# Two activation tensors trade places with a weight buffer and small constants in SBUF

## The chip, the cores and the metric

One core of a Trainium2 chip runs the whole program. The metric is the device time of one execution in microseconds. The kernel before takes 2365.14 us, the median of 3 runs (2362.75 to 2365.38). About 0.2% is what a measurement of this kernel can tell from no change.

## What is computed

A two-layer network after a first block, for 256 latent tokens and 256 context tokens of width 1024, all in float32. The first block has gated linear attention, a spatial gating unit, and an expert layer (PEER) of 16384 single-neuron experts. The second block has two layers of mixed attention and a SwiGLU FFN; in layer 0 the context tokens run through the layer too. Cut to what matters here:

```python
u = expert_down[ii]                                   # PEER, 128 tiles of 128 experts
a = jax.nn.gelu(jnp.einsum('pd,ped->pe', xx, u), approximate=False)
return jnp.einsum('pe,ped->pd', gg * a, expert_up[ii])

def _swiglu(h, w_gate, w_up, w_down):                 # FFN, 22 tiles of 128 hidden channels
    return (jax.nn.silu(h @ w_gate) * (h @ w_up)) @ w_down
```

## The kernel before

Each float32 factor of a large matmul is split into a high and a low part of type float32r, and the product is three matmuls: high by high, high by low, low by high (`pairs`). Activations are turned so that channels lie on partitions, and kept in two split pairs of tensors: HH and HL for the latent stream, HCH and HCL for the context stream (2048 words per partition each). Weights come from memory in chunks of 128 by 1024 words into RAW, a ring of 4 slots. ScalarE copies a chunk's high part into SPL (L814 is its activation), VectorE subtracts for the low part (L1177 its subtraction). SPL is a ring of 3 slots of 2048 words, high part first. SyncE issues each load when the slot's last reader is done (L672).

TensorE reads these in three ways (L1816 is the line of `mm`):
- `feat` loads 128 by 128 words of SPL as the fixed operand and streams 256 columns of HH, HL (or HCH, HCL); 24 matmuls a chunk. It serves queries and keys, the expert layer's first product (`pd`, `pe`) and the FFN's first product (`fh`).
- `tok` loads 128 by 128 words of HH or HL (HCH, HCL) and streams 256 columns of SPL; 24 matmuls a chunk. It serves most input and output projections.
- `second_product` loads 128 by 128 words of WHL, which holds the split hidden activations in three slots of 512 words, and streams 512 columns of SPL; 12 matmuls a chunk. It serves the second product of experts (`pu`) and of the FFN (`fy`).

An FFN step is two chunks of `feat` and one of `second_product`; an expert tile from the 91st on is one chunk of each. For the first 90 tiles the first product is done early, among top-k and gate work (300 to 700 us), and stored in memory as kept. cols and cons hold small constants: biases and norm weights in cols (242 words), the identity, a counting row and rotation tables in cons (468 words). TMP holds, among others, the one-hot rows for the gate's matmuls (`g`), whose two operands both lie in it.

The order of work is written out by hand in `make_plan`, one list of steps that each engine walks through for its own part; waits are on semaphores at points named in `Points`. The SBUF tensors get their places in `program`, by the order of the calls of `sb`; the last argument but the type is the number of 4-byte words in each partition:

```python
RAW = sb("RAW", NRAW * 1024)
SPL = sb("SPL", NSPL * 2048, F32R)
HH, HL = sb("HH", 2048, F32R), sb("HL", 2048, F32R)
WHL = sb("WHL", 3 * 512, F32R)
cols, cons = sb("cols", NCOL), sb("cons", NCON)
```

After these come MOD, AB, ST (736 words together), TMP (2816), HID (256), R (28672, the work area that most stages carve up), and last HCH and HCL, whose room EXT shares at first.

Of the kernel before, what the change touches and what calls it, by code (L numbers as in the profile page):

```python
# [11 lines left out]
F32R = mybir.dt.float32r  # L12
# [351 lines left out]
def program(nc, dram, out_d, xs_d, as_d, vec_d, T):  # L364
    with ExitStack() as st:
        T.begin(nc, st)

        def sb(name, words, dt=F32, where=st):
            return where.enter_context(nc.sbuf_tensor(name, [P, words], dt))
# [3 lines left out]

        RAW = sb("RAW", NRAW * 1024)
        SPL = sb("SPL", NSPL * 2048, F32R)
        HH, HL = sb("HH", 2048, F32R), sb("HL", 2048, F32R)
        WHL = sb("WHL", 3 * 512, F32R)
        cols, cons = sb("cols", NCOL), sb("cons", NCON)
        MOD, AB, ST = sb("MOD", 240), sb("AB", 176), sb("ST", 320)
        TMP, HID = sb("TMP", 2816), sb("HID", 256)  # L380
        R = sb("R", 28672)
# [1862 lines left out]
```

## Time and profile before

| | us |
|---|---|
| median of 3 runs | 2365.14 |
| profiled execution | 2368.63 |
| its span, first instruction to last | 2366.9 |
| TensorE matmuls busy | 2149.0 |
| TensorE weight loads busy (beside the matmuls) | 1928.2 |
| VectorE busy | 1701.9 |
| ScalarE busy | 1133.2 |

The stages, by time in the span: first block's attention and gating to about 300 us; top-k with early expert products to 543; gate and early products to 700; expert tiles with kept hidden values to 953; the other 38 tiles to 1210; attention of layer 0 to 1536; FFN of the context stream to about 1752 and of the latent stream to 1935; attention of layer 1 to 2157; its FFN to the end.

In the views a matmul is given by the tiles it writes and reads (bk is a PSUM bank; of the two that it reads the first one named streams), the partitions and columns of the loaded operand, and the shape that streams. Both float32 and float32r are shown as f32. A matmul's end is modelled, so that the distance between starts tells its pace and the mean duration does not. Rows of the timeline merge neighbours of one kind (x12), and their time is from the first start to the last end.

### The profile page before, as it was taken

Reading aid. Unit: us, or ns where it says so; the run is one execution under the profiler, and the core shown is the slowest. Engines: PE = TensorE matmul, PEld = TensorE weight load, DVE = VectorE, ACT = ScalarE, POOL = GpSimd, SP = SyncE. Lnnn points to the kernel's source line nnn. Section 1 sums busy time; section 2 is a strip of 40 time slices with the busy share of each in tenths; the row PEclk is TensorE's granted clock in tenths of the full one; section 3 lists DMA queues with packets and bytes.
Section 4 is the critical chain, followed back from the end, with each engine's and each line's share of the span. In section 5 each row is a group of like instructions: output and inputs, shape, how many; then the busy total and the mean of one; then the engine's idle time right before and its main releaser. Section 6 shows DMA issues by size and latency. Waiting matters only on the chain.

```text
span 2366.9 us, 37589 instructions
## 1 busy us (share of the span) xinstructions
PE 2149.0 (91%) x14571; PEld 1928.2 (81%) x14571; DVE 1701.9 (72%) x3238; ACT 1133.2 (48%) x1928; POOL 65.9 (3%) x83
## 2 busy tenths in 40 slices
PE   2997889999999999998987898899989998897998
PEld 2987889999997777888975676799989987667997
DVE  5667668889997777778875667578766666765554
ACT  2643344555555444444444555544444455454444
POOL 1000000000000000000001000000000000000000
PEclk9999989999999999999998999999999999999999
DMA  7647645764448888687851120467867764205664
GB/s 283 195 144 261 210 155 185 218 212 145 146 160 266 262 260 262 228 274 236 264 188 62 52 90 27 161 224 243 266 219 250 254 207 130 72 1 158 185 187 131
DMA packets 140015, 441.94 MB, mean 187 GB/s; under 512 B 15672, under 2 KB 38496, under 8 KB 139328
## 3 DMA queue, kind: packets, MB, share of 16 engines
q1 hardware_dynamic: 109440, 396.93, 52.4%
q10 hardware_dynamic: 25776, 23.97, 3.0%
q0 software_dynamic: 4624, 18.64, 2.2%
q8 instruction: 117, 1.92, 0.3%
q14 instruction: 58, 0.48, 0.1%
HBM read 425.72 MB, written 13.76 MB: 186 GB/s over the span
## 4 chain that ended last, share of the span: by engine, by line
PE 47%; DVE 15%; issue 10%; DMA 9%; ACT 5%; POOL 0%; ACTq 0%; DVEq 0%; POOLq 0%; SPq 0%
PE bk L1816 45%; DVE SPL L1177 4%; DMA TMP<-kept 3%; DMA RAW<-in_peer 3%; PE bk L1822 2%; DVE R L1177 2%; ACT R L816 2%; ACT SPL L814 1%; DVE RAW L1211 1%; DMA HID<-kept 1%; DVE R L1186 1%; DVE TMP L1177 1%; DVE ST L1677 1%; ACT R L814 1%; DMA kept<-TMP 1%
## 5 line engine op out<-in xcount | busy, mean ns | idle before, releaser
L1177 DVE TENSOR_TENSOR SPL<-RAW,SPL 128x1024 fp32r<-128x1024 f32 (+1 forms) x614 | 744.0, 1219 | 339.8 <-ACT SPL L814 338.6
L814 ACT ACTIVATE SPL<-RAW 128x1024 fp32r<-128x1024 f32 (+1 forms) x614 | 644.5, 1054 | 617.6 <-PE bk L1816 279.2
L1816 PE MATMUL bk<-HH,SPL 128*128 128x256 f32 x3840 | 747.3, 288 | 22.2 <-DVE SPL L1177 16.0
L1816 PEld LDWEIGHTS bk<-HH,SPL 128*128 128x128 f32 x3840 | 621.0, 194 | 30.0 <-issue 13.6
L1816 PE MATMUL bk<-SPL,WHL 128*128 128x512 f32 x2328 | 554.1, 392 | 14.2 <-DVE WHL L1177 9.2
L1816 PE MATMUL bk<-HL,SPL 128*128 128x256 f32 x1920 | 547.1, 285 | 0.0
L1816 PEld LDWEIGHTS bk<-SPL,WHL 128*128 128x128 f32 x2328 | 428.1, 188 | 108.5 <-issue 20.8
L1816 PEld LDWEIGHTS bk<-HL,SPL 128*128 128x128 f32 x1920 | 372.6, 194 | 2.4
L1816 PE MATMUL bk<-SPL,HH 128*128 128x256 f32 (+1 forms) x1664 | 308.0, 287 | 31.2 <-DVE SPL L1177 24.1
L1816 PEld LDWEIGHTS bk<-SPL,HH 128*128 128x128 f32 x1664 | 262.3, 194 | 40.8 <-issue 29.5
L814 ACT ACTIVATE R<-bk 128x256 f32<-128x256 f32 (+4 forms) x350 | 167.6, 499 | 220.8 <-PE bk L1816 186.6
L1816 PE MATMUL bk<-R 128*64 128x256 f32 (+8 forms) x944 | 216.2, 403 | 25.2 <-ACT R L814 15.9
L1816 PE MATMUL bk<-SPL,HL 128*128 128x256 f32 (+1 forms) x832 | 236.9, 285 | 0.0
L1816 PEld LDWEIGHTS bk<-R 128*64 128x64 f32 (+5 forms) x944 | 122.3, 175 | 90.5 <-issue 29.2
L1211 DVE CUSTOM_DVE_ANT_0 RAW<-RAW,TMP 128x1024 f32<-128x1024 f32 x144 | 174.9, 1221 | 15.3 <-DMA RAW<-in_ada 7.6
L1816 PEld LDWEIGHTS bk<-SPL,HL 128*128 128x128 f32 x832 | 161.5, 194 | 0.0
L1822 PE MATMUL bk<-cons,R 128*128 128x128 f32 (+1 forms) x626 | 100.6, 299 | 54.5 <-DVE R L1186 16.9
L1822 PEld LDWEIGHTS bk<-cons,R 128*128 128x128 f32 (+1 forms) x626 | 77.0, 151 | 85.6 <-issue 23.9
L1816 PE MATMUL bk<-HCH,SPL 128*128 128x256 f32 x704 | 130.1, 284 | 3.8 <-DVE SPL L1177 2.4
L816 ACT ACTIVATE R<-bk,ST 128x512 f32<-128x512 f32 (+1 forms) x120 | 73.3, 614 | 101.3 <-DVE ST L1677 101.1
L1816 PEld LDWEIGHTS bk<-HCH,SPL 128*128 128x128 f32 x704 | 111.2, 192 | 5.8 <-issue 3.6
L1677 DVE TENSOR_REDUCE ST<-bk 128x1 f32<-128x512 f32 (+1 forms) x120 | 68.2, 597 | 53.3 <-PE bk L1816 53.0
(139 smaller groups left out, 1928.3 us busy)
## 6 DMA issues: line engine op xcount, KB each, us to landing
RAW<-in_peer SPq DMA_DIRECT2D x256, 512.0 KB, 4.8
RAW<-in_ada SPq DMA_DIRECT2D x144, 512.0 KB, 4.8
RAW<-in_ffn SPq DMA_DIRECT2D x132, 512.0 KB, 4.4
RAW<-in_win SPq DMA_DIRECT2D x96, 512.0 KB, 4.7
RAW<-in_ffd SPq DMA_DIRECT2D x66, 512.0 KB, 4.4
RAW<-in_wout SPq DMA_DIRECT2D x32, 512.0 KB, 4.8
kept<-TMP ACTq DMA_DIRECT2D x88, 128.0 KB, 3.3
TMP<-kept ACTq DMA_DIRECT2D x66, 128.0 KB, 5.5
```

The source lines that it names most:

```text
L814: ins = e.activation(out, in_, func, bias=bias, scale=scale)
L816: ins = e.activation(out, in_, func, bias=bias, scale=scale, accum_out=accum)
L1177: e.tensor_tensor(out, a, b, op).then_inc(*dve.up(*points))
L1186: e.scalar_tensor_tensor(out=out, in0=a, scalar=s, in1=b, op0=op0, op1=op1).then_inc(*dve.up(*points))
L1211: e.tensor_tensor_reduce(out=raw(n) if last else spare[n in in_ext], in0=raw(n), in1=c, scale=1.0, scalar=0.0, op0=ALU.mult, op1=ALU.add, ...
L1677: e.tensor_reduce(stat(128 + n % 4, 1, s), ps(*key)[:, 0:256 if s else 512], AX.X, ALU.max, negate=True).then_inc(*dve.up(("max", l, s, n)))
L1816: ins = e.matmul(out, lhsT, rhs, start=start, stop=stop, skip_group_check=True)
L1822: ins = e.transpose(b[0:rows, n * P:(n + 1) * P], a, ident)
```

## The change

Three allocations trade places. WHL, cols and cons are allocated straight behind SPL, and HH and HL behind them. Nothing else differs: the same instructions, sizes and waits, at other addresses.

```diff
         SPL = sb("SPL", NSPL * 2048, F32R)
-        HH, HL = sb("HH", 2048, F32R), sb("HL", 2048, F32R)
         WHL = sb("WHL", 3 * 512, F32R)
         cols, cons = sb("cols", NCOL), sb("cons", NCON)
+        HH, HL = sb("HH", 2048, F32R), sb("HL", 2048, F32R)
         MOD, AB, ST = sb("MOD", 240), sb("AB", 176), sb("ST", 320)
```

## Rows read from the trace of the kernel before

**Rows 1.** the page, busy time of each engine
```profile
PE 2149.0 (91%) x14571; PEld 1928.2 (81%) x14571; DVE 1701.9 (72%) x3238; ACT 1133.2 (48%) x1928; POOL 65.9 (3%) x83
```

**Rows 2.** stages: window, length, busy of PE PEld DVE ACT POOL, clock, DMA, GB/s
```profile
543.00:700.00 157.00, 155.86 (x1328) 155.66 (x1328) 154.80 (x546) 87.32 (x197) 0.00 (x0) 0.99 0.46 142
...
953.00:1210.00 257.00, 243.40 (x1554) 220.00 (x1553) 207.96 (x318) 122.94 (x183) 4.79 (x8) 0.98 0.77 250
1210.00:1536.00 326.00, 279.87 (x1708) 216.79 (x1706) 205.60 (x449) 169.16 (x402) 24.32 (x24) 0.92 0.25 83
...
1752.00:1935.00 183.00, 182.87 (x1276) 172.40 (x1276) 123.69 (x167) 82.72 (x115) 0.70 (x1) 0.98 0.78 246
```

**Rows 3.** timeline of TensorE in the last FFN; start, us, line, operation
```profile
2226.11 0.28 PE L1816 MATMUL bk<-HL,SPL 128*128 128x256 f32 x1
...
2226.83 0.28 PE L1816 MATMUL bk<-HL,SPL 128*128 128x256 f32 x1
```

**Rows 4.** timeline of TensorE in the context FFN, behind a WHL group
```profile
1603.94 0.28 PE L1816 MATMUL bk<-HCL,SPL 128*128 128x256 f32 x1
...
1604.64 0.28 PE L1816 MATMUL bk<-HCL,SPL 128*128 128x256 f32 x1
```

**Rows 5.** timeline of TensorE in the context FFN, an earlier run
```profile
1554.99 0.28 PE L1816 MATMUL bk<-HCL,SPL 128*128 128x256 f32 x1
...
1555.67 0.28 PE L1816 MATMUL bk<-HCL,SPL 128*128 128x256 f32 x1
```

**Rows 6.** timeline of TensorE, products in which SPL streams
```profile
278.87 0.28 PE L1816 MATMUL bk<-SPL,HL 128*128 128x256 f32 x1
...
279.59 0.28 PE L1816 MATMUL bk<-SPL,HL 128*128 128x256 f32 x1
...
1493.09 0.28 PE L1816 MATMUL bk<-SPL,HCL 128*128 128x256 f32 x1
...
1493.79 0.28 PE L1816 MATMUL bk<-SPL,HCL 128*128 128x256 f32 x1
```

**Rows 7.** timeline of TensorE, WHL groups of tiles, context FFN and latent FFN
```profile
1113.64 2.91 PE L1816 MATMUL bk<-SPL,WHL 128*128 128x512 f32 x12
...
1119.26 2.91 PE L1816 MATMUL bk<-SPL,WHL 128*128 128x512 f32 x12
...
1617.85 2.88 PE L1816 MATMUL bk<-SPL,WHL 128*128 128x512 f32 x12
...
1626.22 2.88 PE L1816 MATMUL bk<-SPL,WHL 128*128 128x512 f32 x12
...
2221.09 2.91 PE L1816 MATMUL bk<-SPL,WHL 128*128 128x512 f32 x12
...
2229.59 2.91 PE L1816 MATMUL bk<-SPL,WHL 128*128 128x512 f32 x12
```

**Rows 8.** timeline of TensorE, matmuls of the gate
```profile
600.89 0.60 PE L1816 MATMUL bk<-TMP 128*128 128x128 f32 x4
```

**Rows 9.** the chain that ended last; start, us, what
```profile
313.48 78.33 PE bk L1816 x640
...
1752.13 161.66 PE bk L1816 x1128
```

**Rows 10.** waits, 953 to 1210 us; total, times, longest
```profile
ACT SPL L814 <- DMA RAW<-in_peer: 68.0, 34, 4.3
```

**Rows 11.** matmuls by form, 50 to 300 us; busy us, mean ns, idle before
```profile
L1816 PE MATMUL bk<-SPL,HH 128*128 128x256 f32 x896 | 165.5, 287 | 23.3 <-DVE SPL L1177 20.1 <-DVE HL L1177 1.7 <-ACT SPL L814 1.3
```

**Rows 12.** waits, 50 to 300 us
```profile
ACT SPL L814 <- DMA RAW<-in_win: 68.9, 28, 10.3
```

**Rows 13.** matmuls by form, 300 to 543 us
```profile
L1816 PE MATMUL bk<-HH,SPL 128*128 128x256 f32 x1152 | 214.4, 287 | 6.0 <-issue 4.7 <-DVE SPL L1177 1.2
```

**Rows 14.** timeline of TensorE, context FFN at its start
```profile
1538.01 0.41 PE L1816 MATMUL bk<-HCL,SPL 128*128 128x256 f32 x1
...
1538.65 0.41 PE L1816 MATMUL bk<-HCL,SPL 128*128 128x256 f32 x1
```

## Prediction

> **What bounds the kernel now.** I read the page first. TensorE is busy 2149.0 of 2366.9 us, VectorE 1702, ScalarE 1133 [rows 1]: one matmul queue is full nearly all the time, so what counts is the pace of its matmuls and where that pace is really what is waited for. The table of stages [rows 2] gives the second half of that: between 1752 and 1935 us TensorE is busy 182.87 of 183 us, between 543 and 700 both TensorE (155.86) and VectorE (154.80) are, and elsewhere 10 to 50 us of each stage are idle on TensorE.
>
> The change moves no instruction, no wait and no byte of traffic. It moves addresses. From the words of each allocation (4 bytes each, in the order of the code, if the allocator packs them one behind the other as that order suggests), RAW begins at byte 0 of a partition, SPL at 16384, HH at 40960, HL at 49152, WHL at 57344, cols at 63488, cons at 64456, MOD at 66328. After it: WHL at 40960, cols at 47104, cons at 48072, HH at 49944, HL at 58136, and MOD at 66328 again. So everything from MOD on stays; WHL, cols and cons go down by exactly 16384; HH and HL go up by 8984. A whole 16384 leaves a start's place in any block of up to 16384 bytes as it was. 8984 does not: HH and HL begin at a multiple of 8192 now, and 24 bytes past a multiple of 64 (8 past one of 16) afterwards. The question is whether any engine's pace depends on that.
>
> It does seem to, and the kernel holds its own experiment: HCH and HCL are the same tensors for the context stream, read by the same matmuls with the same ring SPL, but they begin at 196248 and 204440, both 24 past a multiple of 64. In the timeline I compare starts. Two of three matmuls read the high half (HH, HCH) and one the low half, so from one on HL to the second next on HL there are six. With HL they begin at 2226.11 and 2226.83 [rows 3]: six 256-column matmuls in 0.72 us, 0.120 each. With HCL at 1603.94 and 1604.64, six in 0.70, 0.117 to 0.1175 each [rows 4]; in other stretches at 1554.99 and 1555.67, six in 0.68, 0.1135 [rows 5]. The same stands in the other product, where the H tensor is the loaded operand and SPL streams: 0.72 us for six with HL, 0.70 with HCL [rows 6]. Within a run of matmuls the pace stays put while k and the ring slot change, that is, while the two reads shift against each other by multiples of 512 bytes; so it is not their distance within 16384 that counts, but something below 512 bytes, or far above.
>
> **The FFN steps** show it at full size. A step is 48 matmuls of 256 columns and 12 of 512 with WHL. In latent FFNs (HH) the WHL groups begin at 2221.09 and 2229.59: 8.50 us a step; in the context FFN (HCH) at 1617.85 and 1626.22: 8.37 [rows 7]. The 0.13 us is 48 times 0.0025 = 0.12 and 0.03 in the WHL group itself (2.91 against 2.88 us for its 12), whose first few matmuls run slow behind a 0.120 run, less rounding.
>
> **Part 1, HH and HL move by 8984.** I take the pace of HCH and HCL for them. Low bits and not the far distance, because of a third sort of matmul: the gate's, whose two operands both lie in TMP, so near each other, and start 24 past a multiple of 64. Four such records take 0.60 us [rows 8], and less 0.28 for the last, three periods are 0.32: 0.107 to 0.11 each. They are plain float32 of 128 columns, so not the same form; but near operands alone don't make 0.120. The saving by stage:
> - FFNs of the latent stream, 22 steps in each of two layers, times 0.13 = 5.7 us. TensorE is the bound there: it is busy 182.87 of 183 us, and the chain from 1752.13 is 161.66 us of matmuls in one piece [rows 2, 9]. The stage moves 246 GB/s, the expert tiles 250 [rows 2], so a step 1.5% shorter can be fed. All of it passes.
> - Expert tiles 90 to 127 (953 to 1210 us), 38 of them with 24 matmuls on HH and HL: 24 times 0.0025 and 0.03 behind them, 0.09 of 5.62 each [rows 7], 3.4 us. But ScalarE there waits 68.0 us for the loads of RAW [rows 10]; I pass half: 1.7.
> - 50 to 300 us: 896 on HH and half as many on HL [rows 11], and 192 more in the query and key products, 1536 in all. ScalarE waits 68.9 us for loads [rows 12], so half passes. These runs begin after idle stretches or transposes; HC runs that did so took either pace, the 0.1175 about twice as often. I take 0.0035 each: 5.4, of which 2.7.
> - 300 to 543 us: 1152 on HH and half as many on HL, 1728 [rows 13]. The chain is TensorE's for 78.33 us in one piece [rows 9], and then shares with the top-k work of VectorE. 1728 times 0.0035 is 6.0, of which I pass 0.7: 4.2.
> - 543 to 700 us: 816 matmuls, nothing. VectorE's one-hots fill it, 154.80 of 157 us, and TensorE waits for them in pieces too short to show.
> - Attention stages: 480 + 664 matmuls (counted off the timeline) times 0.0035 = 4.0; VectorE's and ScalarE's chains carry these stages (TensorE is idle 46 of 326 us in the first [rows 2]), so a third: 1.3.
> Sum: 5.7 + 1.7 + 2.7 + 4.2 + 0 + 1.3 = 15.6 us.
>
> **Part 2, WHL, cols and cons go down by 16384.** WHL's matmuls take 0.227 us in steady runs (2.88 less 0.38 for the last, over 11), and no slot of WHL (2048 bytes apart) or of SPL (8192 apart) has another steady pace. Taken at nothing, 0; bounds from the rows: 0.03 us a group either way, the spread that they have now (2.88 to 2.91), over 194 groups 5.8 us either way, of which I take the middle. cols and cons keep their low bits and are read by short VectorE operations: 0.
>
> **Part 3, writes into HH and HL.** 22 ScalarE splits of 0.6 to 1.06 us fill them; HCH is filled by the same forms. Even a tenth more on all 22 and on VectorE's 22 is below 4 us, mostly beside matmuls; I take 0, and see no gain in them.
>
> [...] The trace shows 0.120 against 0.1175 and 0.1135 for the same form at other addresses [rows 3 to 5]. [...]
>
> **Rivals.**
> - *More than that.* The pace settles on 0.1135 rather than 0.1175 in most runs. The HC runs show both: 0.1135 after a run at 0.120 or after some idle stretches, 0.1175 after WHL groups [rows 4 to 6]. With HH at 0.1135 everywhere, each matmul saves 0.0065: 4408 matmuls outside FFNs and tiles give 28.7, passed as above 15; the tiles 3; the FFNs 2112 times 0.0065 = 13.7. Together about 32, and half way there 24: 2341. Against: in FFNs and tiles each run comes from a WHL group, where HC showed 0.1175. 0.15.
> - *No change.* The HC pace comes from the far address (above 128 KiB), or from which tensors lie in one region, not from low bits; then HH at 49944 is where it was, and the time is 2365. For it: 24 past 64 is not all that tells HCH from HH, and the new HH is 280 past a multiple of 512, HCH 152. Against: the gate's matmuls. 0.15.
> [...]
>
> **How the numbers follow.** The profiled execution took 2368.63 us with a span of 2366.9; it lies 3.5 above the median of 2365.14. Sum: 2368.6 less 15.6 is 2353; against the median, 2349.5; I say 2350. Forecast 0.65 (its own range 2342 to 2358), the rivals 0.15, 0.15 and 0.05. The range 2337 to 2367 holds the forecast, most of the larger gain and the case of no change. A measurement of this kernel tells some 0.2% (4.7 us) from no change. Faster by more: 0.65 + 0.15 = 0.80; within: 0.15; slower: 0.05.
>
> **What would show it.** In the profile after: HH and HL matmuls six in 0.705 us instead of 0.72 (0.68 for the first rival, 0.72 for the second); latent FFN steps of 8.37 us; WHL groups there 2.88; the context FFN still 8.37, tiles 5.54 instead of 5.62; 543 to 700 us as long as before. Wrong would be: steps at 8.50, or steps at 8.37 with the 15 us given back in longer waits for RAW, or new stretches at 0.213.

## The result and the profile after

The changed kernel takes 2353.9 us (median of 6 runs, 2347.3 to 2356.3), the kernel before beside it 2364.3 (6 runs, 2360.2 to 2365.5): a ratio of 0.9946 with a 95% interval of 0.9932 to 0.9961. The forecast was 2350. The profiled executions compare as 2353.1 against 2366.9 us of span, 13.8 less, while the medians are 10.4 apart: the profiled execution of before (2368.63 us) lies above all six of its runs, that of the change (2354.8) near its median. Measured once more (the last experiment), the changed kernel took 2351.3 us, a ratio of 0.9941 (0.9921 to 0.9961).

The page after: busy time of each engine, then two of the costliest groups (busy us, mean ns, idle before).

```profile
PE 2133.9 (91%) x14571; PEld 1912.5 (81%) x14571; DVE 1701.2 (72%) x3238; ACT 1132.4 (48%) x1928; POOL 65.9 (3%) x83
...
L1816 PE MATMUL bk<-HH,SPL 128*128 128x256 f32 x3840 | 737.4, 286 | 22.4 <-DVE SPL L1177 15.7
...
L1816 PE MATMUL bk<-SPL,HH 128*128 128x256 f32 (+1 forms) x1664 | 300.7, 285 | 30.3 <-DVE SPL L1177 24.4
```

The same two groups of the page before:

```profile
L1816 PE MATMUL bk<-HH,SPL 128*128 128x256 f32 x3840 | 747.3, 288 | 22.2 <-DVE SPL L1177 16.0
...
L1816 PE MATMUL bk<-SPL,HH 128*128 128x256 f32 (+1 forms) x1664 | 308.0, 287 | 31.2 <-DVE SPL L1177 24.1
```

TensorE's 14571 matmuls take 15.1 us less than in [rows 1], VectorE's and ScalarE's work is unchanged to 0.8 us. The time went out of the matmuls that read HH and HL. By form, their groups lost 9.9 us (HH streams), 6.0 (HL streams), 7.3 (HH loaded) and 2.2 (HL loaded), and no other group changed by more than 1.2; these four make more than 15.1, since the groups count overlapping matmuls twice (a record on HH lasts 0.286 us in the mean, and the next starts 0.118 us on).

Stages after, cut at the same matmuls as [rows 2] (same columns):

```profile
536.60:693.00 156.40, 155.68 (x1328) 155.24 (x1328) 154.48 (x544) 86.95 (x196) 0.00 (x0) 0.99 0.46 143
946.20:1204.10 257.90, 241.82 (x1554) 217.88 (x1553) 208.00 (x318) 122.63 (x183) 4.79 (x8) 0.98 0.76 249
1204.10:1529.40 325.30, 279.45 (x1707) 215.61 (x1706) 205.49 (x449) 168.76 (x401) 24.32 (x24) 0.91 0.25 83
1744.10:1924.30 180.20, 180.19 (x1276) 169.49 (x1276) 123.56 (x167) 82.53 (x115) 0.70 (x1) 0.99 0.77 249
```

157.0 us of gate work have become 156.4, the tile stage 257.9 from 257.0, the attention stage 325.3 from 326.0, and the latent FFN stage with what follows it 180.2 from 183.0. The last is the stage in which TensorE is never idle (180.19 of 180.20).

Six matmuls on HH and HL in a latent FFN after, to compare with [rows 3], and six on HCH and HCL, to compare with [rows 4]:

```profile
1804.41 0.28 PE L1816 MATMUL bk<-HL,SPL 128*128 128x256 f32 x1
...
1805.12 0.28 PE L1816 MATMUL bk<-HL,SPL 128*128 128x256 f32 x1
```

```profile
1593.77 0.28 PE L1816 MATMUL bk<-HCL,SPL 128*128 128x256 f32 x1
...
1594.48 0.28 PE L1816 MATMUL bk<-HCL,SPL 128*128 128x256 f32 x1
```

0.71 us for six instead of 0.72, and 0.71 for the untouched context tensors; between the starts in nanoseconds, it is 0.1175 to 0.118 each in both. The product in which SPL streams and HL is loaded now has two paces (compare 278.87 in [rows 6]):

```profile
273.50 0.28 PE L1816 MATMUL bk<-SPL,HL 128*128 128x256 f32 x1
...
274.21 0.28 PE L1816 MATMUL bk<-SPL,HL 128*128 128x256 f32 x1
...
2119.09 0.28 PE L1816 MATMUL bk<-SPL,HL 128*128 128x256 f32 x1
...
2119.77 0.28 PE L1816 MATMUL bk<-SPL,HL 128*128 128x256 f32 x1
```

0.71 and 0.68 us for six: 0.118 and 0.1135. WHL groups of tiles, context FFN and latent FFN, to compare with [rows 7]:

```profile
1107.53 2.92 PE L1816 MATMUL bk<-SPL,WHL 128*128 128x512 f32 x12
...
1113.12 2.92 PE L1816 MATMUL bk<-SPL,WHL 128*128 128x512 f32 x12
...
1611.46 2.88 PE L1816 MATMUL bk<-SPL,WHL 128*128 128x512 f32 x12
...
1619.84 2.88 PE L1816 MATMUL bk<-SPL,WHL 128*128 128x512 f32 x12
...
1807.83 2.92 PE L1816 MATMUL bk<-SPL,WHL 128*128 128x512 f32 x12
...
1816.24 2.92 PE L1816 MATMUL bk<-SPL,WHL 128*128 128x512 f32 x12
```

A tile takes 5.59 us (5.62 before), a context step 8.37 or 8.38 as before, a latent step 8.41 (8.50 before). The twelve WHL matmuls of tile and latent step take 2.92, not the 2.88 of the context step. Last, ScalarE's wait for loads in the tile stage, against [rows 10], and the chain in the latent FFN, against [rows 9]:

```profile
ACT SPL L814 <- DMA RAW<-in_peer: 81.7, 35, 5.1
```

```profile
1744.11 155.95 PE bk L1816 x1112
```

The wait reads 81.7 us where it was 68.0, and the chain is still matmuls in one piece. The wait can't be laid on the change: over the same tiles it is 83.0 us in e1, whose matmuls on HH keep their old pace, and 66.5 in e2, which has the pace of the change.

How far ahead of the kernel before the same matmul starts, at the ends of the stages (first the trace of the change, then that of its second measurement, then those of two experiments below, e1 and e3, in which the matmuls on HH and HL have the pace of before; all against the same trace of before). The last two columns tell what a difference between traces is without a gain:

| stage, us of before | change | second | e1 | e3 |
|---|---|---|---|---|
| 0 to 300 | -3.4 | -5.9 | -0.8 | -1.1 |
| 300 to 543 | -3.4 | -3.2 | -0.7 | 0.0 |
| 543 to 700 | -0.2 | 0.0 | +0.6 | 0.0 |
| 700 to 953 | +0.2 | -3.1 | -4.4 | -3.5 |
| 953 to 1210 (tiles) | +0.9 | +1.4 | +2.8 | +2.9 |
| 1210 to 1536 | -0.7 | +0.2 | -0.7 | +0.2 |
| 1536 to 1752 (context FFN) | -1.4 | -2.3 | -1.7 | -3.6 |
| 1752 to 1935 (latent FFN) | -2.7 | -3.0 | -0.9 | -1.3 |
| 1935 to the end | -3.1 | -3.1 | +4.6 | +1.7 |
| all | -13.8 | -19.0 | -1.3 | -4.6 |

The two traces of the changed kernel differ by up to 3.3 us in a stage that waits for loads, and traces without a gain by up to 4.6 from that of before. Clear of that are the first two stages; the latent FFN is 1.4 to 2.1 us below e1 and e3. The other rows can't be laid on the change one by one.

### The profile page after: what moved, and what is told of

The parts are those of the page before. It is cut to its first block, busy times and chain, and to the rows that moved or that the text cites. A ratio compares the mean times of both kernels' runs of the same rounds, so it can differ in the third digit from the quotient of the medians.

```text
span 2353.1 us, 37589 instructions
## 1 busy us (share of the span) xinstructions
PE 2133.9 (91%) x14571; PEld 1912.5 (81%) x14571; DVE 1701.2 (72%) x3238; ACT 1132.4 (48%) x1928; POOL 65.9 (3%) x83
## 4 chain that ended last, share of the span: by engine, by line
PE 46%; DVE 16%; issue 11%; DMA 9%; ACT 5%; POOL 0%; ACTq 0%; DVEq 0%; POOLq 0%; SPq 0%
PE bk L1816 44%; DVE SPL L1177 4%; DMA TMP<-kept 4%; DMA RAW<-in_peer 3%; PE bk L1822 2%; DVE R L1177 2%; ACT SPL L814 2%; ACT R L816 2%; DVE RAW L1211 1%; DVE R L1186 1%; ACT R L814 1%; DVE TMP L1177 1%; DVE ST L1677 1%; DMA kept<-TMP 1%; DVE EXT L1211 1%
## 5 line engine op out<-in xcount | busy, mean ns | idle before, releaser
L1816 PE MATMUL bk<-HH,SPL 128*128 128x256 f32 x3840 | 737.4, 286 | 22.4 <-DVE SPL L1177 15.7
L1816 PEld LDWEIGHTS bk<-HH,SPL 128*128 128x128 f32 x3840 | 611.1, 191 | 30.6 <-issue 13.5
L1816 PE MATMUL bk<-HL,SPL 128*128 128x256 f32 x1920 | 541.1, 282 | 0.0
L1816 PEld LDWEIGHTS bk<-HL,SPL 128*128 128x128 f32 x1920 | 365.4, 190 | 2.5
L1816 PE MATMUL bk<-SPL,HH 128*128 128x256 f32 (+1 forms) x1664 | 300.7, 285 | 30.3 <-DVE SPL L1177 24.4
L1816 PE MATMUL bk<-SPL,HCH 128*128 128x256 f32 (+1 forms) x512 | 97.5, 293 | 8.6 <-DVE HCL L1177 7.0
```

The lines of the kernel that those rows point to most:

```text
L1816: ins = e.matmul(out, lhsT, rhs, start=start, stop=stop, skip_group_check=True)
```

## The addresses, read again

In the programs that the two kernels build to, the tensors have other starts than the prediction's, in bytes of a partition:

```
          before   after            before   after
SPL       32896    32896    WHL     73856    57472
HH        57472    66496    HCH    212800   212800
HL        65664    74688    HCL    220992   220992
```

In both programs RAW starts at 16512, where the prediction has 0, and the tensor behind cols (968 bytes) starts 992 bytes on, the one behind cons (1872 bytes) 1888 bytes on. The starts in the list are all multiples of 64, so "24 past a multiple of 64" describes none of them. What differs is the distance to the ring SPL. Before, HH, HL and WHL lay at a distance that is 0 modulo 256, HCH and HCL at 192; the change puts HH and HL at 64 (320 modulo 512) and leaves WHL at 0, since it moves by exactly 16384. The start of HH also passes 65536 with the change, so a region is not excluded by the list alone, though HL lay above it before (65664) and was as slow as HH (0.120 us a matmul on either). The theory from here on, called *distance*: the pace of a run of matmuls hangs on the distance of its two operands modulo 256. Its rival, *place*: it hangs on where a tensor lies by itself, low bits or region. In the experiments only the order of the `sb` calls is changed, and "(64; 0)" gives the distances of HH and of WHL from SPL modulo 256. Before is (0; 0), the change (64; 0).

## Experiments

Each diff is against the kernel before and shows the order of the allocations behind RAW (behind `SPL` where it isn't named); nothing else differs. The kernels are e1 to e12 in the order in which they stand here. Their code has four more lines ahead of `mm`, so that it is L1820 there.

**Which tensor?** The first kernel has WHL where the change has it and gives HH its distance back; the second gives HH the change's distance and leaves WHL behind it.

```diff
 SPL
-HH, HL | WHL | cols, cons | MOD, AB, ST | TMP, HID
+WHL | HID | HH, HL | cols | cons | MOD | AB | ST | TMP
```

> WHL stands where the change puts it (57472), and behind it HID, so that HH and HL start at 64640 and 72832: the same distance from SPL modulo 512 as in the kernel before (0), while the change gave 320. [...] Theory A (only the distance of HH and HL from SPL modulo 512 counts): HH and HL matmuls back at 0.120 us, latent FFN steps 8.50, time that of before, 2364. Theory B (the gain comes from where WHL and the constants lie, or from HH lying farther away): matmuls at 0.1175, steps 8.41, time as with the change, about 2354.

Measured: 2363.8 us, ratio 0.9998 (0.9979 to 1.0018). Latent WHL groups:

```profile
1811.44 2.91 PE L1820 MATMUL bk<-SPL,WHL 128*128 128x512 f32 x12
...
1819.94 2.91 PE L1820 MATMUL bk<-SPL,WHL 128*128 128x512 f32 x12
```

8.50 us a step: no gain with HH at distance 0, though HH has moved by 7168 bytes and WHL lies where the change has it.

```diff
 SPL
-HH, HL | WHL | cols, cons | MOD, AB, ST | TMP, HID
+cols | cons | HH, HL | AB | WHL | MOD | ST | TMP | HID
```

> The order is SPL, cols, cons, HH, HL, AB, WHL. HH and HL start 320 from SPL modulo 512 as with the change, WHL 0 from it as in both kernels, but behind HH and not ahead. Theory A: all that the change brings, steps of 8.41 us, 0.1175 a matmul, about 2354. Theory B (WHL's place next to SPL carries the gain): 0.120, 2364. Latent FFN steps tell it, a whole kernel within 3 us of the change supports A.

Measured: 2353.0 us, ratio 0.9944 (0.9925 to 0.9964). Latent WHL groups:

```profile
1810.56 2.92 PE L1820 MATMUL bk<-SPL,WHL 128*128 128x512 f32 x12
...
1818.97 2.92 PE L1820 MATMUL bk<-SPL,WHL 128*128 128x512 f32 x12
```

The latent step is 8.41 us and the tile 5.59, as with the change. It is the change's gain with WHL behind HH and with the start of HH below 64 KiB (60352). HH's new place gives all of the gain, within the interval of the measurement; WHL next to SPL is not needed for it.

**What of HH's place?** Four kernels set HH and WHL to 256, 192, 128 and 64.

```diff
+ST | HH, HL | WHL | cols | cons | MOD | AB | TMP | HID         e3 (256; 256)
+AB | HH, HL | WHL | cols | cons | MOD | ST | TMP | HID         e4 (192; 192)
+AB | MOD | HH, HL | WHL | cols | cons | ST | TMP | HID         e5 (128; 128)
+cols | cons | ST | HH, HL | WHL | MOD | AB | TMP | HID         e6 (64; 64)
```

> ST is put ahead of HH, so HH, HL and WHL all start 256 from SPL modulo 512. Theory A with a period of 512: a new pace for HH and HL, other than 0.120, and a new one for WHL (0.227 now), 2354 or less. Theory A with a period of 256 or less: 0.120 and 0.227 as before, 2364. 320 and 192 (the context pair) both gave 0.1175, and both are 64 modulo 128, so a period of 128 says 0.120 here too.

Measured: 2364.4 us, ratio 0.9997 (0.9983 to 1.0011).

```profile
1811.09 2.91 PE L1820 MATMUL bk<-SPL,WHL 128*128 128x512 f32 x12
...
1819.59 2.91 PE L1820 MATMUL bk<-SPL,WHL 128*128 128x512 f32 x12
```

8.50 us a step: 256 is the same as 0.

> AB is put ahead of HH, so HH, HL and WHL all start 192 from SPL modulo 512, the distance that HCH and HCL have. [...] 2328 of those save 6 to 15 us, three quarters of it passes: 2342 to 2350. If WHL has its own reason for 0.227 (it streams twice the columns), 2354.

Measured: 2342.6 us, ratio 0.9899 (0.9881 to 0.9916), 11 us under the change. Two starts on HL six matmuls apart, then two WHL groups, of a latent FFN:

```profile
1804.24 0.28 PE L1820 MATMUL bk<-HL,SPL 128*128 128x256 f32 x1
...
1804.92 0.28 PE L1820 MATMUL bk<-HL,SPL 128*128 128x256 f32 x1
...
1808.89 2.91 PE L1820 MATMUL bk<-SPL,WHL 128*128 128x512 f32 x12
...
1817.10 2.91 PE L1820 MATMUL bk<-SPL,WHL 128*128 128x512 f32 x12
```

0.68 us for six, 0.1135 each, and a step of 8.21 us. The 2328 matmuls from which 6 to 15 us were expected are those on WHL, 12 in each of 194 groups; a shorter time for them at 192 was the author's estimate, and no run shows it: its twelve matmuls take 2.75 us from start to start of the next, 0.229 each, where steady ones took 0.227. The gain lies in the matmuls on HH and HL and, since the context step falls from 8.37 to 8.21 as well, in those on HCH and HCL (e8 below has that part alone).

> AB and MOD ahead of HH: HH, HL and WHL all start 128 from SPL modulo 512. A distance of 256 did nothing, 192 and 320 did, so the period is 256 or a divisor of it. Period 128: 0.120 a matmul, steps 8.50, 2364. Period 256: half a period away, 0.1135 or less, steps under 8.21, 2335 to 2345.

Measured: 2364.3 us, ratio 0.9996 (0.9984 to 1.0009).

```profile
1806.46 2.94 PE L1820 MATMUL bk<-SPL,WHL 128*128 128x512 f32 x12
...
1814.94 2.94 PE L1820 MATMUL bk<-SPL,WHL 128*128 128x512 f32 x12
```

8.47 us a step; the starts on HH and HL come 0.115 to 0.123 apart, 0.119 in the mean, where at distance 0 they come evenly at 0.120, and context steps alternate between 8.22 and 8.43. So 128 is not the same as 0, and of the distances tried the pattern closes at 256; but it gains nothing. Neither of the two cases expected came in full: a period of 128 had said 8.50, one of 256 less than 8.21.

> cols, cons and ST ahead of HH: HH, HL and WHL all start 64 from SPL modulo 512. The change's 320 is the same modulo 256, and with a period of 128 also the 192 of the run before is. Period 128: like 192 for all, steps 8.21, about 2343. Period 256: HH as in the change, 0.1175 in FFNs, WHL at a pace of its own, steps 8.3 to 8.45, 2347 to 2356.

Measured: 2355.0 us, ratio 0.9957 (0.9943 to 0.9972).

```profile
1805.76 2.96 PE L1820 MATMUL bk<-SPL,WHL 128*128 128x512 f32 x12
...
1814.21 2.96 PE L1820 MATMUL bk<-SPL,WHL 128*128 128x512 f32 x12
```

HH runs as in the change, which is at 320: another pair that is 256 apart and behaves alike. But the WHL group is longer (2.96 against 2.92 us), and the step 8.45.

**HH's and WHL's share of the best layout.** One kernel has HH alone at 192, one WHL alone.

```diff
+AB | HH, HL | cols | cons | WHL | MOD | ST | TMP | HID         e7 (192; 0)
+HH, HL | AB | WHL | cols | cons | MOD | ST | TMP | HID         e8 (0; 192)
```

> HH and HL 192 from SPL, WHL 0 from it. If HH's distance alone decides: as with all three at 192, steps 8.21, about 2343. If HH gained 0.1135 there only since WHL's groups ahead of it ran at another pace: 0.1175, steps as in the context FFN (same distances), 8.37, about 2352.

Measured: 2348.4 us (2344.0 to 2361.0), ratio 0.9942 (0.9922 to 0.9962).

```profile
1806.15 2.88 PE L1820 MATMUL bk<-SPL,WHL 128*128 128x512 f32 x12
...
1814.53 2.88 PE L1820 MATMUL bk<-SPL,WHL 128*128 128x512 f32 x12
```

8.37 or 8.38 us a step, with 2.88 for the WHL group: the context step of before, which has HCH at 192 and WHL at 0. This is what the prediction took the change to be.

> HH and HL 0 from SPL as before, WHL 192. If WHL's part of the gain was its own: its group shorter than 2.75, steps below 8.50, under 2362. If WHL only sets the entry of HH runs: HH stays 0.120 whatever comes before, WHL matmuls 0.229 as with all at 192, so steps 8.51 to 8.53 and 2364 to 2368.

Measured: 2367.1 us, ratio 1.0000 (0.9987 to 1.0013). Two WHL groups of the context FFN, then two of a latent FFN:

```profile
1609.26 2.91 PE L1820 MATMUL bk<-SPL,WHL 128*128 128x512 f32 x12
...
1617.47 2.91 PE L1820 MATMUL bk<-SPL,WHL 128*128 128x512 f32 x12
...
1805.78 2.91 PE L1820 MATMUL bk<-SPL,WHL 128*128 128x512 f32 x12
...
1814.28 2.91 PE L1820 MATMUL bk<-SPL,WHL 128*128 128x512 f32 x12
```

Latent steps stay at 8.50, since HH is at 0. The context step, which is (192; 192) here, falls from 8.37 to 8.21, without a byte of HCH moved. So where WHL lies sets, through the group that runs ahead, which of two paces a run at 192 takes here.

**Distance or place, decided.** Two kernels put a tensor ahead of SPL, so that the ring moves and with it all distances to HCH and HCL, which stay where they are.

```diff
+AB | SPL | HH, HL | WHL | cols | cons | MOD | ST | TMP | HID   e9 (0; 0), HCH 0
+MOD | SPL | AB | HH, HL | WHL | cols | cons | ST | TMP | HID   e10 (192; 192), HCH 0
```

> AB (704 bytes) is put ahead of the ring: SPL, HH, HL and WHL all move up by 704 bytes, so their own places in a block of 256 bytes change (by 192) but HH and WHL keep distance 0 from SPL. HCH and HCL stay where they are, and their distance from SPL goes from 192 to a multiple of 256. Theory (only the distance of the two operands modulo 256 counts): HH matmuls stay at 0.120 us and latent FFN steps at 8.50; the context FFN, which was at 8.37 with the same HCH addresses, goes to 8.50 as well: about 2366, ratio 1.000 to 1.002. Rival (each tensor's own address counts): HH changes its pace, and the context step stays at 8.37; with HH at 192 of its own block the time could go to 2354 or below.

Measured: 2372.8 us, ratio 1.0028 (1.0015 to 1.0041). Context FFN, then latent FFN:

```profile
1610.75 2.91 PE L1820 MATMUL bk<-SPL,WHL 128*128 128x512 f32 x12
...
1619.25 2.91 PE L1820 MATMUL bk<-SPL,WHL 128*128 128x512 f32 x12
...
1809.17 2.91 PE L1820 MATMUL bk<-SPL,WHL 128*128 128x512 f32 x12
...
1817.67 2.91 PE L1820 MATMUL bk<-SPL,WHL 128*128 128x512 f32 x12
```

Both at 8.50. HCH and HCL, at the very addresses where their step took 8.37, have become as slow as HH; HH, moved by 704 bytes together with the ring, has kept its 0.120. *Place* has fallen for HCH and HCL. For HH the pair of e4 and e9 shows it too: by the order of allocations HH, HL and WHL start at 58176, 66368 and 74560 in both, only SPL and AB have moved, and the latent step is 8.21 us in e4 and 8.50 here. The time is 7 us above what was expected and 7.6 above that of before. The longer context steps make 2.9 of it (22 times 0.13); the rest is not explained.

> MOD is put ahead of the ring and AB behind it: HH and WHL are 192 from SPL modulo 256 as in the layout of e4_all_192, all three 960 bytes higher than there, while HCH is now a multiple of 256 from SPL. Theory (distance alone): HH matmuls at 0.1135 us, latent FFN steps 8.21, context FFN steps slow, 8.49 to 8.50, where they were 8.21 to 8.37 in all layouts so far: 22 steps times 0.13 = 3 us more than e4, about 2345, ratio 0.991. Rival (own addresses): latent steps not at 8.21, context steps unchanged, 2354 to 2365.

Measured: 2348.3 us (2344.2 to 2358.8), ratio 0.9942 (0.9919 to 0.9965), span 2342.5.

```profile
1605.84 2.91 PE L1820 MATMUL bk<-SPL,WHL 128*128 128x512 f32 x12
...
1614.34 2.91 PE L1820 MATMUL bk<-SPL,WHL 128*128 128x512 f32 x12
...
1802.80 2.91 PE L1820 MATMUL bk<-SPL,WHL 128*128 128x512 f32 x12
...
1811.02 2.91 PE L1820 MATMUL bk<-SPL,WHL 128*128 128x512 f32 x12
```

8.50 in the context FFN and 8.22 (8.21 in most) in the latent one, in the same run and with the same code: the two streams have changed roles. The steps are as expected, the median is 3 us above it. This run and e5 have HH, HL and WHL at the same addresses (HH at 59136) and differ in the place of SPL: 8.47 us a step there, 8.21 here. SPL starts at 128 modulo 256 in e4 and e5 and at 64 in e9 and e10. That step makes HH slower from e4 to e9 and faster from e5 to e10. Places modulo 256 that count each by itself would have to give it the same sign both times; only the two places together, as in the distance, give both.

**The best layout beside the change.** The kernel with everything at 192 and the changed kernel, on one chip, in five rounds.

> The layout of e4_all_192 once more, beside the changed kernel on the same chip, with more rounds. Expected 2342 to 2345, ratio 0.990, latent FFN steps 8.21: 8 to 11 us under the changed kernel. If the earlier 2342.6 was a lucky draw, it is 2350 or above.

Measured: 2344.0 us (2340.1 to 2346.1), ratio 0.9906 (0.9886 to 0.9926).

> The changed kernel once more, on the same chip as the layout with distance 192. Expected 2353 to 2355, ratio 0.995, latent FFN steps 8.41.

Measured: 2351.3 us (2348.4 to 2354.7), ratio 0.9941 (0.9921 to 0.9961). The ranges of the two don't touch: calling AB between SPL and HH takes 21 us off the kernel before and 7 us off the change.

**The runs in one table.** From each trace, the mean time between the starts of neighbouring 256-column matmuls of one product, in ns, leaving out gaps over 130 ns, which are waits or stretches at a granted clock of 0.50 (before, 1537.0 to 1542.2 us: 0.213 us a matmul). In `feat` the H tensor streams and SPL is loaded; in `tok` it is the other way round. In the last column stands the start of the streamed tensor less that of the loaded one, modulo 256, for `feat` and for `tok`.

| kernel | HH; WHL | feat on HH, HL | tok on HH, HL | latent step, us | streamed less loaded |
|---|---|---|---|---|---|
| before | 0; 0 | 119.8 | 119.5 | 8.50 | 0; 0 |
| change | 64; 0 | 117.8 | 115.1 | 8.41 | 64; 192 |
| e1 | 0; 0 | 119.8 | 119.5 | 8.50 | 0; 0 |
| e2 | 64; 0 | 117.8 | 114.7 | 8.41 | 64; 192 |
| e3 | 0; 0 | 119.8 | 119.5 | 8.50 | 0; 0 |
| e4 | 192; 192 | 114.8 | 117.2 | 8.21 | 192; 64 |
| e5 | 128; 128 | 118.9 | 118.4 | 8.47 | 128; 128 |
| e6 | 64; 64 | 117.7 | 114.9 | 8.45 | 64; 192 |
| e7 | 192; 0 | 116.3 | 117.0 | 8.37 | 192; 64 |
| e8 | 0; 192 | 119.8 | 119.5 | 8.50 | 0; 0 |
| e9 | 0; 0 | 119.7 | 119.5 | 8.50 | 0; 0 |
| e10 | 192; 192 | 115.1 | 117.0 | 8.21 | 192; 64 |
| e11 (as e4) | 192; 192 | 115.0 | 116.7 | 8.21 | 192; 64 |
| e12 (the change) | 64; 0 | 117.6 | 114.9 | 8.41 | 64; 192 |

Read by the last column the two products agree: 119.5 to 119.8 at 0, 116.7 to 117.8 at 64, 118.4 to 118.9 at 128, and 114.7 to 116.3 at 192. That the sign of the distance counts is my reading of this table after the fact, and no run was made to test it. The context tensors fit it less well: with HCH at 192 their `tok` matmuls, at 64 by this reading, had means of 115.2 to 116.8 over twelve traces. Why the chip does any of this is open.

## Why the prediction was right, and where it was not

**The core was right.** That only addresses move, that an address sets the pace of a matmul, and that the kernel carried the evidence in its two streams: all held, with one word to add: it is an address relative to the other operand's. So did the paces: HH went from 0.120 to 0.1175, the context FFN stayed at 8.37, 543 to 700 us stayed within 0.6 us of its length. The time came 3.9 us above the forecast, inside its own range; the gain was 10.4 us by the medians where 15.6 was forecast.

**The address working was wrong, and the right pace came out by luck.** The step "HH and HL begin ... 24 bytes past a multiple of 64" took the sum of the sizes for the addresses. It made HH after and HCH equal in their low bits; by distance they are not (64 and 192). Both distances show 0.1175 in `feat`, so the transfer worked there. It did not work in the WHL groups nor in `tok`. The prediction's own remark, that the pace stays while the reads shift by multiples of 512 bytes, so that something below 512 counts, pointed to the distance as well as to a tensor's own low bits; it took the second without a reason. Its one further argument, the gate's matmuls, is of no weight: both their operands lie in TMP, so their distance was never measured against another, and TMP too starts at a multiple of 64 (85824).

**FFN steps: 0.13 forecast, 0.09 measured.** The term was 48 times 0.0025 and 0.03 for the WHL group. The first part came about as large as it is between the two streams before, 0.10: 8.50 less 2.75 for the group is 5.75, 8.41 less 2.76 is 5.65. The second had the wrong sign: the group was to get 0.03 shorter and got 0.01 longer. The gaps between the starts of the group, in ns:

```
before, latent   233 236 228 233 231 226 227 227 226 227 227 226   2747
after, latent    241 224 231 236 228 233 231 226 227 227 226 227   2757
(192; 0), latent 226 227 227 226 227 227 226 227 227 226 227 227   2720
```

With WHL at distance 0, a group starts irregularly behind a run at distance 0 or 64 and evenly behind one at 192 and 0.1175, where the prediction had seen its 2.88. Over 44 steps the saving is 3.8 us (0.087 each), not 5.7.

**Tiles: 0.09 each forecast, 0.03 measured; what passed is not resolved.** For the same reason the 38 tiles can save only 1.1 us, where 3.4 was forecast and half of it passed on. The stage became 0.9 us longer (1.4 in the second trace) against the trace of before, but 2.8 and 2.9 us longer in e1 and e3, where no matmul on HH is faster. So these traces neither show that a stage which waits for loads hands the gain back nor that half of it passes. Nor does a faster tile settle it: at 5.49 us in most tiles the stage was 1.3 us shorter than before in e11, and 0.9 longer in e4, the same kernel with part of its tiles at 5.59.

**50 to 300 us: 2.7 forecast, 3.4 and 5.9 measured. 300 to 543 us: 4.2 forecast, 3.4 and 3.2.** Of the `tok` matmuls on HH and HL, which lie in the first of these and in the attention stages, some 56% ran at 0.1135 over the whole trace. Together 6.9 was forecast, and 6.8 and 9.1 came, where e1 and e3 show 1.5 and 1.1.

**Attention: 1.3 forecast.** From 1210 to 1536 us and from 1935 to the end the traces show 3.8 and 2.9 us less; the last FFN has 1.8 of it (20 steps of 0.09), so 2.0 and 1.1 are left. That is of the forecast size, but e1 and e3 are 4.6 and 1.7 us longer than before in the last of these stages, so that the term is neither borne out nor refuted. The 1.4 to 2.3 us of the context FFN stage, where no step is faster, are 1.7 and 3.6 in e1 and e3, so they need be no gain of the change.

**Part 2, WHL and constants at nothing,** held: steady WHL matmuls keep 0.227, and e2 has the same time without WHL ahead of HH. It held since the move left WHL's distance at 0. A move that changes it can cost as much as the bound of 0.03 us a group or more: undisturbed groups take 2.75 with WHL at 192 (e4) and 2.80 at 64 (e6), in place of 2.72 (e7). **Part 3,** the writes, held: VectorE 1701.2 from 1701.9 us, ScalarE 1132.4 from 1133.2.

**The loaded tensor and the stream.** In e9 the same HCH, at the same place, goes from 8.37 to 8.50 us a step when SPL, the tensor loaded beside its stream, has moved. e4 and e9 show the same on HH (8.21 and 8.50). So where the loaded operand lies bears on the pace of the stream here; how the two meet no run shows.

**The rivals.** *More than that* (0.1135 in most runs, 2341) did not come from this change but from the layout at (192; 192), which took 2342.6 and 2344.0 us. Its condition was read well: "0.1135 after a run at 0.120 or after some idle stretches, 0.1175 after WHL groups" is what WHL at distance 0 does; with WHL at 192 most runs behind it settle on 0.1135 too. *No change* by region fell with e1, e2 and e9. *Slower*, with its 0.05, did not come: the tile stage, the attention stage and the latent FFN were granted 0.98, 0.91 and 0.99 of the clock where it was 0.98, 0.92 and 0.98; over the whole execution it is 0.964 where it was 0.969, and 0.964 to 0.971 in the six runs of the changed kernel. The 0.213 us in the prediction's last sentence is the pace of [rows 14], at a granted clock of 0.50. Matmuls of 256 columns that start 0.205 to 0.222 us behind the one before number 217 in the trace of before, 264 and 253 in those of the change, 217 and 188 in e1 and e3: some 40 more than before, about 4 us by an estimate from 0.213 less 0.1175 each.

## What to carry to other kernels

Where matmuls run back to back, compare the spacing of the same form on different tensors. Here it was 0.120, 0.1175 or 0.1135 us, 2 to 5% apart, and went with the distance between streamed and loaded tensor modulo 256. With a difference of that size, try an order of allocations that changes this distance, and read the true starts from the built program instead of adding up sizes (the 968 bytes of cols take 992 here). Judge it by the step of a loop that TensorE bounds: 0.09 us of 8.50 shows here in every pass, while in a stage that waits for loads two traces of kernels of one pace differ by more than the gain (the tile stage by 2.8 us, e1 against before, where the tiles can save 1.1). And look at what the neighbouring product's distance does: the best layout here came from setting both (2342.6 us with HH and WHL at 192, 2348.4 with HH alone there, 2367.1 with WHL alone).

## What the runs showed of the hardware

- Most 256-column float32r matmuls, their weight loads beside them, started 0.120 us apart (HH at 0, before), 0.1175 (HH at 64, the change; HCH at 192 behind WHL at 0, before) or 0.1135 (HH at 192, e4), by the distance of the two operands modulo 256; 512-column ones in steady groups 0.2267 (WHL at 0, before), about 0.229 (192, e4) or 0.233 (64, e6).
- In these traces a run settles on a pace early and then keeps it. Behind a WHL group at 192 the first gaps of a run in e4 are 117, 117, 118, 122 and 118 ns, and from there on 113 and 114. At distance 192 both 0.1135 and 0.1175 are stable, and what ran ahead bears on which: context steps of 8.21 us with WHL at 192 (e8), 8.37 with WHL at 0, HCH at 192 in both. In e4 the first tiles ran at 5.59 us and those from 1092 us on at 5.49, with idle time between them; e11, the same kernel, ran at 5.49 from the start, so the distances alone don't settle it.
- 128 bytes apart (e5) is not half-way between good and bad: the mean on HH and HL is 118.9 ns, near the 119.8 at 0, with an uneven spacing (0.115 to 0.123 us).
